# The mixer's triangular inverse: five levels on 32 by 32 blocks, the last level written out

## The chip, the cores and the metric

The kernel is one program on one core of a Trainium2 chip. The metric is the device time of one execution in microseconds, as the median of several. The core's engines work side by side and wait for each other through semaphores: TensorE (PE in the rows; PEld is its weight loads) multiplies into PSUM, which has 8 banks; VectorE (DVE) and ScalarE (ACT) read PSUM and write SBUF; GpSimd (POOL) and SyncE (SP) issue transfers here.

## The reference

The network is two blocks. The first has two layers, and in each a feed-forward part, a mixer of two branches and a second feed-forward part; the second block (attention with a context, pooling, experts) isn't touched. Branch A of the mixer is a linear recurrence, forward and backward in time over 256 positions, for 8 heads of width 64:

```python
def step(state, inp):
    r_t, w_t, k_t, v_t, kk_t, a_t = inp
    sa = jnp.einsum('bhvk,bhk->bhv', state, -kk_t)
    state = (state * w_t[:, :, None, :]
             + sa[..., None] * (kk_t * a_t)[:, :, None, :]
             + v_t[..., None] * k_t[:, :, None, :])
    y_t = jnp.einsum('bhvk,bhk->bhv', state, r_t)
    return state, y_t
```

Written for chunks of 64 positions, the steps of one chunk are a linear system: with L the strictly triangular 64 by 64 matrix of the products of the scaled `kk` rows, each head and chunk needs the inverse of (1 - L).

## The kernel before

`rwkv_tiles` does this for one layer. It runs over NT = 2 tiles of 128 positions, so four times in the program. A tile has two chunks of 64 (partitions 0 to 63 and 64 to 127) and two lanes, g = 0 forward and g = 1 backward; each lane has four of the eight PSUM banks. Heads are counted n = 0 to 7, the first four (e = 0) and the last four (e = 1) in different banks. Every engine has its own written-out instruction order; names such as `g3`, `x3` and `t3` are counts of semaphores that the order passes (`ON_PE`, `ON_DVE`), and for each step both lanes follow one another.

In a tile: PE forms cumulative decays (L1994, L1996), turns the scaled rows round (L2005), and forms the score matrices `s1` (L2016); DVE masks them. "natural" (L2025) is L in natural order, `akv` (L2031) a product that ACT copies, "across" (L2036) the transposed L of the last four heads. DVE builds `x` (identity plus the neighbouring entries of L) and `xT`, its transpose. These are inverses of 2 by 2 diagonal blocks. Each of the five levels doubles the blocks: PE multiplies L and `x` (L2048), DVE masks the result into `gm` (which keeps the part that joins two blocks), PE multiplies again for the addition to `x` (L2060) and to `xT` (L2065), DVE adds both. In the last level only `xT` is needed: L2070, and for the last four heads an identity product (L2074) that brings `xT` into the same PSUM bank. All are products of 64 by 64 matrices in fp32, on one of four quarters of PE's array: the rows are those of the operand's partitions, the columns those of the output's. `xT` and `gm` lie in the tile named `decays` in lane 0 and in `raw_weights` in lane 1, `x` in the tile named `inverse`.

Behind the levels follow the products with the inverse (L2083), the transition parts (L2093), the outputs (L2100, L2102) and the fresh state (L2111). `norm` puts small unrelated work on DVE between the levels. The next stage (`finish_mixers`) and its loads start behind the last tile.

Of the kernel before, what the change touches and what calls it, by code (L numbers as in the profile page):

```python
# [36 lines left out]
CH = 64  # L37
NPAIR = NHA // 2
# [21 lines left out]
def constant_table():  # L60
# [18 lines left out]
    parts["tri"] = np.stack([np.stack([b, u] * 2, 1) for b, u in ((cr < cc, cr <= cc), (cr > cc, cr >= cc))], 1)  # L79
    merge = []  # L80
    for g in range(2):
        for lv in range(6):
            b = 1 << lv
            later = (cr > cc) if g == 0 else (cr < cc)
            merge.append((cr // (2 * b) == cc // (2 * b)) & (cr // b != cc // b) & later)
    parts["merge"] = np.stack(merge, 1).reshape(P, 2, 6, CH)
# [1721 lines left out]
class Milestones:  # L1808
# [5 lines left out]
    def count(self, unit, name):  # L1814
# [5 lines left out]
                   + ["natural", "akv", "across"] + [f"{w}{n}" for n in LEVELS for w in ("g", "x", "t") if (w, n) != ("x", LEVELS[-1])]  # L1820
# [103 lines left out]
def rwkv_tiles(k, r, kk, kd, beta, v, sig, qT, move, fresh, y, norm):  # L1924
# [15 lines left out]
    across = {n: [chunks[(ch + n // NPAIR) % 2] for ch in range(2)] for n in range(NHA)}  # L1940
# [7 lines left out]
    with ExitStack() as c:  # L1948
        lanes = []
        for g in range(2):  # L1950
# [13 lines left out]
            x = k.sb("inverse", [P, NHA, CH], ctx=c)  # L1964
# [3 lines left out]
            xT, gm = (grid(ex[:, n, :], NHA, CH) for n in range(2))  # L1968
            akv, xa, u0 = ex[:, 2, :], ex[:, 3, :], m[:, R, :]
            lanes.append((ex, m, mT, s1, ends, x, dw, wc, xT, gm, akv, xa, u0))  # L1970

        with nc.Block() as block:
# [5 lines left out]
            def _(pe):  # L1978
                def wait_dve(g, j, name):
                    pe.wait_ge(on_dve[g], ON_DVE.count(j, name))  # L1980
# [4 lines left out]
                for j in range(NT):  # L1985

                    for g, (ex, m, mT, s1, ends, x, dw, wc, xT, gm, akv, xa, u0) in enumerate(lanes):
# [12 lines left out]
                    for g, (ex, m, mT, s1, ends, x, dw, wc, xT, gm, akv, xa, u0) in enumerate(lanes):  # L2000
# [8 lines left out]
                    for g, (ex, m, mT, s1, ends, x, dw, wc, xT, gm, akv, xa, u0) in enumerate(lanes):  # L2009
# [10 lines left out]
                    for g, (ex, m, mT, s1, ends, x, dw, wc, xT, gm, akv, xa, u0) in enumerate(lanes):  # L2020
# [13 lines left out]
                        for q in range(NPAIR):  # L2034
                            for ch, cs in enumerate(chunks):
                                last = nc.tensor.matmul(k.bank(4 * g + 1)[chunks[1 - ch], q * CH:q * CH + CH], mT[HA:, q, B, cs],  # L2036
                                                        mT[HA:, q, A, cs], start=True, stop=True)
                        last.then_inc(on_pe[g], 1)

                    for n in LEVELS:  # L2040
                        for g, (ex, m, mT, s1, ends, x, dw, wc, xT, gm, akv, xa, u0) in enumerate(lanes):
# [9 lines left out]
                        for g, (ex, m, mT, s1, ends, x, dw, wc, xT, gm, akv, xa, u0) in enumerate(lanes):  # L2051
                            wait_dve(g, j, f"g{n}")
                            if n > 1:

                                wait_dve(g, j, f"t{n - 1}")
# [1810 lines left out]
```

## Time and profile before

| | us |
|---|---|
| median of 3 runs (lowest, highest) | 3064.29 (3060.4, 3069.22) |
| span of the profiled execution | 3065.8 |
| PE busy, of the span | 2698.3 (88%) |
| DVE busy | 2115.4 (69%) |
| ACT busy | 1318.2 (43%) |
| GpSimd busy | 584.7 (19%) |
| first product L2025 to last L2111, four tiles | 47.1, 48.5, 49.1, 51.3 |

The span reaches from the first to the last instruction of the profiled execution; the view gives no other time of it. Busy shares are means over stages with different limits; what a change in one stage is worth is read from that stage.

### The profile page before, as it was taken

The numbers are of one execution on the slowest core, as the hardware profiler recorded it, in microseconds if no ns is written. First come the engines' busy times: TensorE is split into PE (matmuls) and PEld (weight loads), VectorE is DVE, ScalarE is ACT, GpSimd is POOL, SyncE is SP. The second block draws the span as 40 slices with busy tenths as digits, with TensorE's granted clock in tenths as the row PEclk, the third lists the DMA queues.
The fourth block names the chain that finished last, engine by engine and source line by source line (L and its number), as shares of the span: only waits on it lengthen the run. The fifth ranks groups of instructions, "written<-read, shape, count | busy, mean of one in ns | idle before, by whom it ended". The sixth has DMA issues, their size and how long they took to land. (4 is left out here: it accounts for less than half of the span.)

```text
span 3065.8 us, 45491 instructions
## 1 busy us (share of the span) xinstructions
PE 2698.3 (88%) x16982; PEld 1810.9 (59%) x16982; DVE 2115.4 (69%) x3898; ACT 1318.2 (43%) x2949; POOL 584.7 (19%) x516
## 2 busy tenths in 40 slices
PE   7999987999999997899989998877777998777776
PEld 6887775788788777778876754323222754223232
DVE  6765776785776677567645777777765777777764
ACT  5443444543543443344434354444443344444443
POOL 0000000000000000000000344444442345444442
PEclk9999999999999999899999999999999999999999
DMA  8855201696775520268653699999998799999997
GB/s 308 284 189 178 93 4 48 248 308 242 256 275 204 177 72 4 98 220 304 245 211 119 270 427 426 426 427 427 427 427 359 294 426 427 427 427 427 427 426 300
DMA packets 256877, 864.66 MB, mean 282 GB/s; under 512 B 15632, under 2 KB 139408, under 8 KB 184080
## 3 DMA queue, kind: packets, MB, share of 16 engines
q0 software_dynamic: 73728, 536.90, 41.6%
q1 hardware_dynamic: 182928, 324.85, 30.2%
q8 instruction: 134, 2.20, 0.3%
q14 instruction: 87, 0.71, 0.1%
HBM read 853.04 MB, written 8.65 MB: 281 GB/s over the span
## 5 line engine op out<-in xcount | busy, mean ns | idle before, releaser
L3659 POOL DMA_INDIRECT raw_weights<-peer_rows,expert_ids x208 | 235.7, 1133 | 2053.9 <-DVE expert_ids L152 1777.9
L3769 PE MATMUL banks<-raw_weights,diagonals 128*128 128x512 f32 x832 | 396.9, 618 | 92.5 <-ACT diagonals L185 92.5
L483 PE MATMUL banks<-weight_parts_hi,normedT_hi 128*128 128x512 f32 (+2 forms) x1152 | 454.4, 394 | 18.9 <-DVE weight_parts_lo L1446 7.2
L485 PE MATMUL banks<-weight_parts_hi,normedT_lo 128*128 128x512 f32 (+2 forms) x1152 | 442.8, 384 | 0.0
L484 PE MATMUL banks<-weight_parts_lo,normedT_hi 128*128 128x512 f32 (+2 forms) x1152 | 442.7, 384 | 0.0
L3769 PE MATMUL banks<-query_weights,diagonals 128*128 128x512 f32 x704 | 334.2, 613 | 68.9 <-ACT diagonals L185 68.3
L161 DVE CUSTOM_DVE_ANT_0 modulation<-raw_weights,normed 128x1024 f32<-128x1024 f32 x208 | 255.2, 1227 | 134.6 <-DMA raw_weights<-peer_rows,expert_ids 123.5
L3769 PEld LDWEIGHTS banks<-raw_weights,diagonals 128*128 128x128 f32 x832 | 152.5, 194 | 327.9 <-ACT diagonals L185 187.5
L185 ACT ACTIVATE gelu<-dots 128x1 f32<-128x1 f32 x512 | 102.4, 200 | 509.9 <-DVE dots L161 509.1
L3769 PE MATMUL banks<-modulation,diagonals 128*128 128x512 f32 x512 | 249.4, 623 | 63.1 <-ACT diagonals L185 63.0
L161 DVE CUSTOM_DVE_ANT_0 modulation<-query_weights,normed 128x1024 f32<-128x1024 f32 x176 | 216.0, 1227 | 112.8 <-DMA query_weights<-peer_rows,expert_ids 102.9
L3769 PEld LDWEIGHTS banks<-query_weights,diagonals 128*128 128x128 f32 x704 | 128.5, 193 | 266.5 <-ACT diagonals L185 150.0
L483 PEld LDWEIGHTS banks<-weight_parts_hi,normedT_hi 128*128 128x128 f32 x1152 | 218.9, 190 | 67.7 <-issue 20.2
L485 PEld LDWEIGHTS banks<-weight_parts_hi,normedT_lo 128*128 128x128 f32 x1152 | 218.6, 190 | 39.7
L3659 POOL DMA_INDIRECT query_weights<-peer_rows,expert_ids x176 | 199.8, 1135 | 219.4 <-PE banks L3769 201.4
L484 PEld LDWEIGHTS banks<-weight_parts_lo,normedT_hi 128*128 128x128 f32 x1152 | 219.0, 190 | 36.8 <-issue 1.3
L185 ACT ACTIVATE diagonals<-constants,coefficients 128x128 f32<-128x128 f32 x512 | 205.6, 402 | 40.4 <-PE banks L3769 3.8
L3769 PEld LDWEIGHTS banks<-modulation,diagonals 128*128 128x128 f32 x512 | 93.1, 193 | 211.7 <-ACT diagonals L185 129.8
L161 DVE CUSTOM_DVE_ANT_0 modulation<-modulation,normed 128x1024 f32<-128x1024 f32 x128 | 156.9, 1226 | 76.0 <-DMA modulation<-peer_rows,expert_ids 68.6
L1446 DVE TENSOR_TENSOR weight_parts_lo<-raw_weights,weight_parts_hi 128x4096 fp32r<-128x4096 f32 (+1 forms) x52 | 177.7, 3436 | 20.4 <-ACT weight_parts_hi L1384 20.4
L3659 POOL DMA_INDIRECT modulation<-peer_rows,expert_ids x128 | 149.0, 1164 | 173.7 <-PE banks L3769 163.5
L157 DVE SCALAR_TENSOR_TENSOR side_sums<-side_weights,conditions,side_sums 128x512 f32<-128x512 f32 x224 | 165.5, 751 | 15.9 <-issue 0.9
(407 smaller groups left out, 4494.2 us busy)
## 6 DMA issues: line engine op xcount, KB each, us to landing
raw_weights<-ffn_in SPq DMA_DIRECT2D x86, 1024.0 KB, 7.5
side_weights<-mod_tiles SPq DMA_DIRECT2D x48, 1024.0 KB, 5.4
raw_weights<-ffn_out SPq DMA_DIRECT2D x44, 1024.0 KB, 6.3
raw_weights<-w_in SPq DMA_DIRECT2D x28, 1024.0 KB, 5.0
query_weights<-peer_w_q SPq DMA_DIRECT2D x16, 1024.0 KB, 10.9
raw_weights<-w_in SPq DMA_DIRECT2D x10, 1536.0 KB, 6.6
raw_weights<-w_branch SPq DMA_DIRECT2D x8, 1024.0 KB, 7.4
raw_weights<-w_out SPq DMA_DIRECT2D x8, 1024.0 KB, 5.3
```

Source lines behind the costliest of these rows:

```text
L157: return self.nc.vector.scalar_tensor_tensor(out=out, in0=a, scalar=s, in1=b, op0=op0, op1=op1)
L161: return self.nc.vector.tensor_tensor_reduce(out=out, in0=a, in1=b, scale=1.0, scalar=0.0, op0=ALU.mult, op1=ALU.add, accum_out=total)
L185: return self.nc.scalar.activation(out, a, func, bias=bias, scale=scale, **kw)
L483: nc.tensor.matmul(out, lhs.hi, rhs.hi, start=start, stop=False)
L484: nc.tensor.matmul(out, lhs.hi, rhs.lo, start=False, stop=False)
L485: return nc.tensor.matmul(out, lhs.lo, rhs.hi, start=False, stop=stop)
L1446: nc.vector.tensor_tensor(parts.lo[:, t % 2, cs], w_in.raw(k, t, t % 2)[:, cs], parts.hi[:, t % 2, cs].bitcast(F32), ALU.subtract).then_in ...
L3659: nc.gpsimd.indirect_dma_start(out=ring.rows(g), out_offset=None, in_=table, in_offset=bass.IndirectOffsetOnAxis(ap=ids[:, n, t:t + 1], ax ...
L3769: last = nc.tensor.matmul(k.bank(2 * j + half), diag[:, g % DIAGS, :], ring.rows(g)[:, D + half * BANK:D + (half + 1) * BANK], start=t == ...
```

## The change

Levels 1 to 4 leave the two off-diagonal 32 by 32 blocks of each 64 by 64 inverse empty, so the change keeps `x`, `xT` and `gm` packed: only the 32 by 32 diagonal blocks, four blocks down the partitions and 32 columns a head. The products of these levels become products of 32 by 32 blocks. DVE's steps work on 256 instead of 512 elements a partition. The transposed L is now formed by products for all heads, together with the natural one. The last level is written out: one product for the joining block of each chunk, then placements of `xT`'s blocks in a full 64 by 64 grid by products with halves of an identity (`halves`), then the second product into the free corner, and one DVE copy to `full`. The mask table has five levels of 32 columns instead of six of 64.

```diff
-            xT, gm = (grid(ex[:, n, :], NHA, CH) for n in range(2))
+            xT, gm = (grid(ex[:, 0, n * NHA * SUB:(n + 1) * NHA * SUB], NHA, SUB) for n in range(2))
+            full = grid(ex[:, 1, :], NHA, CH)
...
                         for q in range(NPAIR):
-                            for cs, (e, ks) in corners:
-                                last = nc.tensor.matmul(k.bank(4 * g + 2 * e)[cs, q * CH:q * CH + CH], mT[ks, q, A, cs],
-                                                        mT[ks, q, B, cs], start=True, stop=True)
+                            for ts in subs:
+                                for e in range(2):
+                                    nc.tensor.matmul(k.bank(4 * g + 2 * e)[ts, q * SUB:q * SUB + SUB],
+                                                     mT[chunks[e], q, A, ts], mT[chunks[e], q, B, ts], start=True, stop=True)
+                        for q in range(NPAIR):
+                            for b, ts in enumerate(subs):
+                                for e in range(2):
+                                    at = (NPAIR + q) * SUB
+                                    last = nc.tensor.matmul(k.bank(4 * g + 2 * e)[moved[e][b], at:at + SUB],
+                                                            mT[chunks[e], q, B, ts], mT[chunks[e], q, A, ts], start=True, stop=True)
...
                             for h in by_turns:
-                                for cs, to in zip(chunks, across[h]):
-                                    last = nc.tensor.matmul(k.bank(4 * g + 2 + h // NPAIR)[to, h % NPAIR * CH:h % NPAIR * CH + CH],
-                                                            s1[cs, h, 0, :], x[cs, h, :], start=True, stop=True)
+                                e, at = h // NPAIR, h % NPAIR * SUB
+                                for b, ts in enumerate(subs):
+                                    within = slice(b % 2 * SUB, b % 2 * SUB + SUB)
+                                    last = nc.tensor.matmul(k.bank(4 * g + 2 + e)[moved[e][b], at:at + SUB],
+                                                            s1[ts, h, 0, within], x[ts, h, :], start=True, stop=True)
...
+                            for h in by_turns:
+                                e, at = h // NPAIR, (NPAIR + h % NPAIR) * SUB
+                                for ts, to in zip(subs, moved[e]):
+                                    last = nc.tensor.matmul(k.bank(4 * g + 2 + e)[ts, at:at + SUB], xT[to, h, :], gm[to, h, :],
+                                                            start=True, stop=True)
                             last.then_inc(on_pe[g], 1)
...
+                            for h in by_turns:
+                                for to in subs:
+                                    last = nc.tensor.matmul(k.bank(4 * g + 1)[to, h * SUB:h * SUB + SUB], gm[to, h, :], xT[to, h, :],
+                                                            start=True, stop=True)
+                            last.then_inc(on_pe[g], 1)
...
+                        wait_dve(g, j, f"t{LEVELS[-1] - 1}")
+                        for h in by_turns:
+                            e, at = h // NPAIR, h % NPAIR * CH
+                            for ch, cs in enumerate(chunks):
+                                to = chunks[ch ^ e]
+                                for w in range(2):
+                                    nc.tensor.matmul(k.bank(4 * g + e)[cs, at + w * SUB:at + w * SUB + SUB],
+                                                     C("halves")[to, w, :], xT[to, h, :], start=True, stop=True)
+                        wait_dve(g, j, f"g{LEVELS[-1]}")
+                        for h in by_turns:
+                            e, at = h // NPAIR, h % NPAIR * CH
+                            for first in (g, 2 + g):
+                                then = first ^ 1
+                                to = moved[e][then]
+                                last = nc.tensor.matmul(k.bank(4 * g + e)[subs[first], at + then % 2 * SUB:at + then % 2 * SUB + SUB],
+                                                        gm[to, h, :], xT[to, h, :], start=True, stop=True)
+                        last.then_inc(on_pe[g], 1)
...
-                                o.add(xT[:, 0:NPAIR], xT[:, 0:NPAIR], k.bank(4 * g + 1, NPAIR, CH))
-                                o.copy(xT[:, NPAIR:], k.bank(4 * g + 3, NPAIR, CH), free=True)
-                                dve.drain()
-                                dve.sem_inc(on_dve[g], 1)
+                                o.copy(full.rearrange("p (e q) n -> p e (q n)", e=2), k.ps[:, 4 * g:4 * g + 2, 0:NPAIR * CH],
+                                       free=True).then_inc(on_dve[g], 1)
```

On PE one level reads so before (level 3 of the first tile; each row is a run of equal products, with their size and number, and a count here is of fp32 products):

```order
L2048 MATMUL banks<-inverse,scores 64x64 x16
L2048 MATMUL banks<-inverse,raw_weights 64x64 x16
L2060 MATMUL banks<-decays 64x64 x16
L2065 MATMUL banks<-decays 64x64 x16
L2060 MATMUL banks<-raw_weights 64x64 x16
L2065 MATMUL banks<-raw_weights 64x64 x16
```

and so in the change, at the same place:

```order
L2058 MATMUL banks<-inverse,scores 32x32 x32
L2058 MATMUL banks<-inverse,raw_weights 32x32 x32
L2066 MATMUL banks<-decays 32x32 x32
L2071 MATMUL banks<-decays 32x32 x32
L2066 MATMUL banks<-raw_weights 32x32 x32
L2071 MATMUL banks<-raw_weights 32x32 x32
```

The order of the groups stays; each group has twice the products, of a quarter of the outputs. The last level on PE before, lane 0 to the first rows of lane 1 (the two lines alternate head by head):

```order
L2048 MATMUL banks<-inverse,scores 64x64 x16
L2048 MATMUL banks<-inverse,raw_weights 64x64 x16
L2070 MATMUL banks<-decays 64x64 x4
L2074 MATMUL banks<-decays,constants 64x64 x2
...
L2070 MATMUL banks<-raw_weights 64x64 x4
```

and in the change:

```order
L2081 MATMUL banks<-inverse,scores 32x32 x16
L2081 MATMUL banks<-inverse,raw_weights 32x32 x16
L2092 MATMUL banks<-decays,constants 64x32 x32
L2100 MATMUL banks<-decays 32x32 x16
L2092 MATMUL banks<-raw_weights,constants 64x32 x32
L2100 MATMUL banks<-raw_weights 32x32 x16
```

Here the placements (L2092) come ahead of the second product (L2100); of both there were 24 products a lane before and are 48 now. On DVE one level reads so before:

```order
L138 TENSOR_TENSOR decays<-banks,constants 128x512
L138 TENSOR_TENSOR raw_weights<-banks,constants 128x512
L138 TENSOR_TENSOR inverse<-inverse,banks 128x512
L138 TENSOR_TENSOR decays<-decays,banks 128x512
L138 TENSOR_TENSOR inverse<-inverse,banks 128x512
L138 TENSOR_TENSOR raw_weights<-raw_weights,banks 128x512
```

and in the change:

```order
L142 TENSOR_TENSOR decays<-banks,constants 128x256
L142 TENSOR_TENSOR raw_weights<-banks,constants 128x256
L142 TENSOR_TENSOR inverse<-inverse,banks 128x256
L142 TENSOR_TENSOR decays<-decays,banks 128x256
L142 TENSOR_TENSOR inverse<-inverse,banks 128x256
L142 TENSOR_TENSOR raw_weights<-raw_weights,banks 128x256
```

Nothing moved there; the sizes are halved. In all, PE's program has 13327 products instead of 11279.

## Rows read from the trace of the kernel before

**Rows 1.** The page: busy time, transfers, and the queue of kind "instruction" (packets, MB, share).
```profile
PE 2698.3 (88%) x16982; PEld 1810.9 (59%) x16982; DVE 2115.4 (69%) x3898; ACT 1318.2 (43%) x2949; POOL 584.7 (19%) x516
...
DMA packets 256877, 864.66 MB, mean 282 GB/s; under 512 B 15632, under 2 KB 139408, under 8 KB 184080
...
q8 instruction: 134, 2.20, 0.3%
```

**Rows 2.** Windows, L2025 to L2070: length, busy (records) of PE, PEld, DVE, ACT, POOL; clock; DMA.
```profile
373.40:403.00 29.60, 23.31 (x1000) 22.10 (x992) 25.94 (x52) 13.96 (x69) 0.00 (x0) 0.94 0.02 5
435.70:469.70 34.00, 23.53 (x1004) 22.18 (x994) 29.61 (x51) 8.82 (x34) 0.00 (x0) 0.95 0.02 4
1131.00:1162.30 31.30, 24.02 (x1002) 22.41 (x992) 26.07 (x54) 14.05 (x70) 0.00 (x0) 0.95 0.02 5
1195.60:1229.90 34.30, 24.61 (x1002) 23.54 (x992) 29.57 (x51) 8.82 (x34) 0.00 (x0) 0.90 0.02 4
sum 129.20, PE 95.47 PEld 90.24 DVE 111.20 ACT 45.65 POOL 0.00; mean PE 23.87 PEld 22.56 DVE 27.80 ACT 11.41 POOL 0.00
```

**Rows 3.** Windows from L2070 to the last L2111: the first of four, and their sum.
```profile
403.00:420.20 17.20, 14.39 (x609) 13.63 (x610) 9.67 (x18) 0.00 (x0) 0.00 (x0) 1.00 0.02 4
...
sum 68.70, PE 57.27 PEld 54.53 DVE 38.55 ACT 0.00 POOL 0.00; mean PE 14.32 PEld 13.63 DVE 9.64 ACT 0.00 POOL 0.00
```

**Rows 4.** Waits of PE in the whole run: us in total, times, longest.
```profile
PE banks L2060 <- DVE decays L138: 24.8, 16, 2.7
```

**Rows 5.** PE's timeline, first tile: start, length, group, and the idle time before it.
```profile
401.56 0.62 PE L2048 MATMUL banks<-inverse,scores 64*64 64x64 f32 x27 [0.65 <-issue]
...
416.00 0.28 PE L2111 MATMUL banks<-scaled,ends 64*64 64x64 f32 x3 [0.43 <-issue]
...
419.45 0.28 PE L2111 MATMUL banks<-raw_weights,ends 64*64 64x64 f32 x3 [0.43 <-issue]
```

**Rows 6.** Windows cut at PE's restarts: five of layer 0, seven of layer 1.
```profile
401.50:405.30 3.80, 2.65 (x127) 2.38 (x127) 2.48 (x6) 0.89 (x2) 0.00 (x0) 1.00 0.02 4
...
409.05:412.50 3.45, 2.54 (x128) 2.40 (x128) 2.46 (x4) 0.00 (x0) 0.00 (x0) 1.00 0.02 5
412.50:415.95 3.45, 3.02 (x128) 2.88 (x128) 1.98 (x3) 0.00 (x0) 0.00 (x0) 1.00 0.02 5
...
sum 17.90, PE 14.79 PEld 13.96 DVE 10.81 ACT 0.89 POOL 0.00; mean PE 2.96 PEld 2.79 DVE 2.16 ACT 0.18 POOL 0.00
...
1149.40:1153.35 3.95, 2.78 (x127) 2.50 (x127) 3.29 (x8) 3.18 (x19) 0.00 (x0) 1.00 0.03 6
...
sum 25.90, PE 20.28 PEld 19.00 DVE 18.22 ACT 9.29 POOL 0.00; mean PE 2.90 PEld 2.71 DVE 2.60 ACT 1.33 POOL 0.00
```

**Rows 7.** DMA from 409 to 421 us: GB/s in 40 slices of 0.3 us, and the queue.
```profile
GB/s 0 0 0 55 0 0 0 0 0 0 0 0 0 0 0 55 0 0 0 0 0 0 0 0 0 0 0 55 0 0 0 0 0 0 0 0 0 0 55 0
...
q8 instruction: 4, 0.07, 2.0%
```

**Rows 8.** PE's timeline: level 4 of the first tile, and one wait of the second.
```profile
397.77 0.69 PE L2060 MATMUL banks<-decays 64*64 64x64 f32 x32 [0.68 <-DVE decays L138]
398.29 1.04 PE L2065 MATMUL banks<-decays 64*64 64x64 f32 x30
399.12 0.27 PE L2060 MATMUL banks<-raw_weights 64*64 64x64 f32 x2
...
400.62 0.28 PE L2048 MATMUL banks<-inverse,scores 64*64 64x64 f32 x4
...
450.97 0.69 PE L2060 MATMUL banks<-decays 64*64 64x64 f32 x32 [2.65 <-DVE decays L138]
```

**Rows 9.** DVE's timeline in the first tile: steps of 512 and of 256 elements.
```profile
373.44 2.47 DVE L138 TENSOR_TENSOR raw_weights<-banks,constants 128x512 f32<-128x512 f32 x4
...
375.83 0.75 DVE L138 TENSOR_TENSOR inverse<-banks,constants 128x256 f32<-128x256 f32 x2
...
398.60 0.69 DVE L138 TENSOR_TENSOR inverse<-inverse,banks 128x512 f32<-128x512 f32 x1 [0.29 <-PE banks L2060]
```

More of the change, by code:

```diff
@@ L37 @@
 CH = 64
+SUB = 32
 NPAIR = NHA // 2
@@ L1985, in _ @@
                 for j in range(NT):
[L1987 removed]
+                    for g, (ex, m, mT, s1, ends, x, dw, wc, xT, gm, full, akv, xa, u0) in enumerate(lanes):
                         bank = [k.bank(4 * g + b) for b in range(4)]
@@ L1998, in _ @@
                         last.then_inc(on_pe[g], 1)
-                    for g, (ex, m, mT, s1, ends, x, dw, wc, xT, gm, akv, xa, u0) in enumerate(lanes):
+                    for g, (ex, m, mT, s1, ends, x, dw, wc, xT, gm, full, akv, xa, u0) in enumerate(lanes):
                         wait_act(g, j, "chunk")
@@ L2007, in _ @@
                             last.then_inc(on_pe[g], 1)
-                    for g, (ex, m, mT, s1, ends, x, dw, wc, xT, gm, akv, xa, u0) in enumerate(lanes):
+                    for g, (ex, m, mT, s1, ends, x, dw, wc, xT, gm, full, akv, xa, u0) in enumerate(lanes):
                         wait_act(g, j, "turn3")
@@ L2033, in _ @@
                         last.then_inc(on_pe[g], 1)
[L2034 to L2041, printed above, removed]
+                    for n in LEVELS[:-1]:
+                        for g, (ex, m, mT, s1, ends, x, dw, wc, xT, gm, full, akv, xa, u0) in enumerate(lanes):
                             if n == 1:
@@ new lines, in _ @@
+                            last.then_inc(on_pe[g], 1)
+                            for h in by_turns:
[3 more added lines that the diff above has]
+                            last.then_inc(on_pe[g], 1)
+                    for g, (ex, m, mT, s1, ends, x, dw, wc, xT, gm, full, akv, xa, u0) in enumerate(lanes):
+                        wait_dve(g, j, f"x{LEVELS[-1] - 1}")
+                        for h in by_turns:
+                            e, at = h // NPAIR, h % NPAIR * SUB
+                            for first in (g, 2 + g):
+                                then = first ^ 1
+                                last = nc.tensor.matmul(k.bank(4 * g + 2 + e)[moved[e][then], at:at + SUB],
+                                                        s1[subs[first], h, 0, then % 2 * SUB:then % 2 * SUB + SUB],
+                                                        x[subs[first], h, :], start=True, stop=True)
+                        last.then_inc(on_pe[g], 1)
@@ L2079, in _ @@
+                    for g, (ex, m, mT, s1, ends, x, dw, wc, xT, gm, full, akv, xa, u0) in enumerate(lanes):
                         wait_dve(g, j, f"t{LEVELS[-1]}")
@@ L2095, in _ @@
                         last.then_inc(on_pe[g], 1)
-                    for g, (ex, m, mT, s1, ends, x, dw, wc, xT, gm, akv, xa, u0) in enumerate(lanes):
+                    for g, (ex, m, mT, s1, ends, x, dw, wc, xT, gm, full, akv, xa, u0) in enumerate(lanes):
                         wait_dve(g, j, "u0")
@@ L2118, in _ @@
                 for j in range(NT):
-                    for g, (ex, m, mT, s1, ends, x, dw, wc, xT, gm, akv, xa, u0) in enumerate(lanes):
+                    for g, (ex, m, mT, s1, ends, x, dw, wc, xT, gm, full, akv, xa, u0) in enumerate(lanes):
                         if j:
@@ L2171, in _ @@
                         last.then_inc(on_dve[g], 1)
-                    for g, (ex, m, mT, s1, ends, x, dw, wc, xT, gm, akv, xa, u0) in enumerate(lanes):
+                    for g, (ex, m, mT, s1, ends, x, dw, wc, xT, gm, full, akv, xa, u0) in enumerate(lanes):
                         for b in (0, 2, 1, 3):
@@ L2216, in _ @@
                             norm.dve_products(o, n)
-                    for g, (ex, m, mT, s1, ends, x, dw, wc, xT, gm, akv, xa, u0) in enumerate(lanes):
+                    for g, (ex, m, mT, s1, ends, x, dw, wc, xT, gm, full, akv, xa, u0) in enumerate(lanes):
                         wait_pe(g, j, "xa")
```

105 lines of the change are left out of this document (45 added, 60 removed).

## The prediction, made before the changed kernel had run

> **What bounds the kernel now.** I read the page first: TensorE (PE) has a matmul in flight for 88% of it and VectorE (DVE) is busy for 69% [rows 1]. That says nothing yet of the stage which the change touches. The mixer's tiles run four times (two layers, two tiles of 128 positions each), so I then read the windows of these four stretches. From the first product of the inverse (L2025) to the first product of its last level's second half (L2070) the four take 29.6, 34.0, 31.3 and 34.3 us, 129.2 us in all, each with about 1000 matmul records [rows 2]. From there to the tile's last product (L2111) they take 68.7 us in all, with 608 or 609 records each [rows 3]. Hardly anything is transferred in them (DMA share 0.02), and GpSimd does nothing (0.00 busy).
>
> The chain of waits then gives two things that stop PE in these stretches. One is plain: the product with `gm` (L2060) waits for DVE's masks, 24.8 us over 16 waits [rows 4]. The other carries no engine's name. In PE's timeline the stream stops in the middle of a group of equal matmuls, which wait for no semaphore, and goes on 0.4 to 0.7 us later ("issue"): at 401.56, 416.00, 419.45 and more [rows 5]. I cut the windows at these restarts. Each piece then holds 127 or 128 matmuls and as many weight loads, which is 256 instructions, whatever they compute; five pieces in layer 0 take 17.9 us and seven in layer 1 take 25.9 us, which is 43.8 / 12 = 3.65 us a piece, from 3.45 to 3.95 [rows 6]. The DMA view shows who paces this: queue q8, "instruction", moves 134 packets and 2.20 MB in the whole run, 16 KB each, and 2 x 16982 PE instructions are 253 a packet [rows 1]. Between 409 and 421 us it moves 4 packets, and they come at even distances of 11 or 12 slices of 0.3 us, between PE's restarts [rows 7]. So PE's own instructions are streamed in blocks of 256, one block at a time, and a block takes about 3.65 us to be replaced. Two pieces tell that the time is the fetch's and not the array's: with 2.40 us of weight loads the piece takes 3.45 us, and with 2.88 us also 3.45 [rows 6]. The buffer is short: blocks follow the fetches one for one, and the first stall, at 401.56, comes although the 1000 records before it took 29.6 us, which is slower (3.79 us for 128) than blocks arrive [rows 2, 5].
>
> So the second part of each tile is bound by instruction supply now: 608 records are 4.75 blocks, 68.7 / 4 / 4.75 = 3.62 us each, the fetch's own pace. The first part is close to that bound: 1000 records are 7.8 blocks, 28.5 us at 3.65, against 29.6 to 34.3 measured.
>
> **The change, part by part.** All counts are matmul records, two for each fp32 product of the listing (a group of 16 products shows as x32, [rows 8]), and each comes with one weight load.
> - *Levels 1 to 4.* Per level and lane three groups of 16 products on 64x64 tiles become three groups of 32 products on 32x32 tiles. Both lanes: 192 records a level become 384; four levels: 768 become 1536.
> - *Before the levels.* The products for `x` (16 a lane) and for `xT` (8) become 32 and 32: both lanes, 96 records become 256. The `akv` products stay (64).
> - *Last level's first product.* 16 a lane before and after (64 records).
> - These are all of the first part: 992 records become 1920, that is 15 blocks of 128 for 7.75.
> - *Last level's second half.* 16 products and 8 identity products a lane become 32 placements and 16 products: 96 records become 192. With the 512 unchanged records behind it the second part goes from 608 to 704, 5.5 blocks.
> - *VectorE.* The elementwise steps of a level work on 256 elements a partition instead of 512. Two such steps of 256 take 0.75 us together, four of 512 take 2.47 us [rows 9], so one costs 0.37 instead of 0.62 us. Six a level save 1.5 us of DVE a level. The three steps that build `full` become one copy of 512 elements. I cost all this at nothing: what hides it is PE's stall. If that cover were gone the saving would count, which is the first rival.
> - *PE's own time.* A group of 32 records on 64x64 tiles starts its successor after 0.52 us (L2060) or 0.83 us (L2065) [rows 8]. For 64 records on 32x32 tiles there is no row. Below: half the columns a record and twice the tiles in use, 0.26 and 0.42. Above: the same time a record as now, 1.04 and 1.66. A level of the change (L2058, L2066, L2071, each for two lanes) is then 1.9 to 7.5 us of PE. On its ring come two DVE steps (0.8 us), two hand-overs of some 0.3 us (the wait in the row at 398.60, [rows 9]) and DVE's side work, up to 2.0 us (L2060 waited 2.65 us in tile 1 and 0.68 us where DVE had nothing else, [rows 8]): at most 10.9 us. Its three blocks take 3 x 3.65 = 10.95 us to arrive. So even the upper bound does not reach over the fetch, and I take no PE time on top.
> - *Constants.* The table is 288 columns a partition smaller, 0.15 MB once at the start; at the 282 GB/s that the run moves on average [rows 1] that is 0.5 us at most, and I take 0.
>
> Sum. First part: 15 blocks, less the part of one that lies ready when the stretch begins. That credit is between 0 and 1 block; I take a half, since PE's pace just before it is as near to the fetch's as behind it. 14.5 x 3.65 = 52.9 us a tile, 211.7 us for four, against 129.2: **+82.5 us**. Second part: 5.5 x 3.65 = 20.1, 80.3 for four, against 68.7: **+11.6 us**. Nothing runs beside these stretches that could take the loss: the transfers for the next stage are issued behind them. Together +94 us. Against the profiled execution (its span 3065.8 us, which is all that the view gives, 1.5 us over the median 3064.29 and inside 3060.4 to 3069.22) that is 3160; against the median **3158 us**.
>
> Bounds. Lower: the shortest piece seen, 3.45 us, and a whole block of credit: 14 x 3.45 x 4 = 193.2 and 5.5 x 3.45 x 4 = 75.9, together 269.1 - 197.9 = +71, so 3135. Upper: the longest piece, 3.95, and no credit: 15 x 3.95 x 4 = 237 and 86.9, +126, so 3190.
>
> **A rule against this.** The row says that PE stalls at the end of each block of 256 instructions, 3.65 us apart [rows 6]. The Trainium skill (Runtime: NRT & Kernel Launch, section Instruction fetch mechanics) gives the same block, 16 KiB or 256 instructions, but says that fetching it is "mostly hidden", and that PE holds 2048 instructions. By that page eight blocks would lie ready at a tile's start, and the estimate would be (20.5 - 8) x 3.65 = 46 us a tile instead of 49.5 now, about 3050. The trace agrees on the block's size and not on the rest: were eight blocks stored, the 7.8 of the first part would have been there before the stall at 401.56. What a deep store would do to this kernel is part of rival 1.
>
> **The rivals.**
> 1. *Faster: instruction supply is no limit, because blocks come sooner when asked sooner or because enough of them lie ready at a tile's start, and the levels run at the pace of PE and DVE.* A level is now a ring: `tadd` of lane 1, `gm` of lane 0, then four PE groups (2.85 us from 397.77 to 400.62, [rows 8]). With smaller steps two DVE steps give 0.25 us each and the PE groups up to 1.4 us: up to 1.9 us a level and 31 us over 16 levels; half to all of it gives 3033 to 3049. It decides if a block arrives in less than 197.9 / 4 / 20 = 2.47 us. For it speaks that PE waits for DVE at all [rows 4], so supply is not always last; against it that no piece is under 3.45 us [rows 6]. The Trainium skill (TensorEngine Tiling (Array Packing), section Overview) promises up to four times for 32-wide tiles; no row here shows one. Chance 5%.
> 2. *No change*, if the gain of rival 1 and a milder stall meet, at 2.3 to 2.6 us a block (3055 to 3073). Chance 3%.
> 3. *A smaller loss*: the unseen short blocks (1 us of work each) let the next fetch be asked for sooner, so that a block takes 2.8 to 3.4 us: 20 x 3.0 x 4 = 240, +42, so 3075 to 3130. The equal times at 2.40 and 2.88 us of work speak against it. Chance 7%.
> 4. *A larger loss*: PE now rests for most of each block. In the four first parts the granted clock is 0.94, 0.95, 0.95 and 0.90, the lowest where the waits are longest [rows 2], so it falls from 2.4 to 1.2 GHz for moments there, after PE has waited for DVE. If it stays low into the second part, whose 2.9 us of work a block [rows 6] would become 5.8, each block loses 2.1 us: two blocks a tile are +17, so 3175 to 3215. Chance 10%, half of it above my range.
> 5. The forecast itself, 3135 to 3190: 75%.
>
> **How the numbers follow.** The likeliest case gives 3158. The range takes in its bounds and a little of rivals 3 and 4: 3125 to 3195. A measurement of this kernel tells some 0.3% (9 us) from no change. Faster: rival 1, 5%. Within 0.3%: 3%. Slower: the rest, 92%.
>
> **What would show it.** Right: q8 moves 166 packets instead of 134; windows cut at restarts in the levels still hold 128 matmuls and take about 3.65 us, with some 1 to 2 us of weight loads in them instead of 2.4 to 2.9; the waits of L2066 for DVE are nearly gone and "issue" stands in their place; the first parts take 51 to 55 us, the second ones 20; the busy shares of PE and DVE in these stretches fall. Wrong: pieces of 128 matmuls in the levels under 2.5 us, or fewer than 160 packets on q8 (then the small products need fewer instructions than I count), or PE groups on 32x32 tiles that take over 1.8 us each, in which case the array itself is the limit and the loss is larger.

## The result and the profile after

The changed kernel takes 3198.2 us (median of 4 runs, 3192.55 to 3204.55), the kernel before 3063.8 in the same comparison (4 runs, 3060.4 to 3069.22). The ratio is 1.0429, 95% interval 1.0413 to 1.0446: slower by 134 us. Forecast were 3158 us and a range of 3125 to 3195, so the sign came as said, and so did the main mechanism, PE's waits for its own instructions; the size lies 40 us off, 3 us outside the range. The largest part of that comes from a term that the prediction had put at nothing, the size of the constants' table. The profiled execution of the changed kernel has a span of 3202.7 us, 136.9 more than before's 3065.8.

The page after: busy time, granted clock, data rate by slice, and the instruction queue, to be read against [rows 1].

```profile
span 3202.7 us, 53603 instructions
PE 2746.7 (86%) x21078; PEld 1843.7 (58%) x21078; DVE 2078.0 (65%) x3874; ACT 1318.0 (41%) x2949; POOL 592.5 (19%) x516
...
PEclk9999876999999996679999999999999999999999
...
GB/s 297 283 186 175 63 4 43 132 313 271 238 300 197 177 82 4 9 148 248 283 229 118 181 411 421 421 421 421 421 421 397 246 421 421 421 422 421 421 419 294
...
q8 instruction: 166, 2.72, 0.4%
```

PE has 4096 more matmul records, and queue q8 moves 166 packets, to the packet the number of the prediction. Windows from the tile's first product of the inverse (L2032) to the first placement (L2092), the stretches of [rows 2]:

```profile
375.40:429.65 54.25, 26.77 (x1924) 24.82 (x1920) 16.62 (x46) 13.72 (x68) 0.00 (x0) 0.55 0.02 5
466.30:520.65 54.35, 26.88 (x1924) 24.90 (x1920) 19.70 (x45) 8.81 (x34) 0.00 (x0) 0.57 0.02 5
1185.70:1241.40 55.70, 27.59 (x1924) 25.36 (x1920) 16.68 (x46) 13.72 (x68) 0.00 (x0) 0.54 0.02 5
1279.50:1334.35 54.85, 26.40 (x1926) 24.02 (x1920) 19.72 (x45) 8.81 (x34) 0.00 (x0) 0.59 0.02 4
sum 219.15, PE 107.64 PEld 99.11 DVE 72.72 ACT 45.05 POOL 0.00; mean PE 26.91 PEld 24.78 DVE 18.18 ACT 11.26 POOL 0.00
```

Windows from there to the last product (L2137), as [rows 3]: the first, the last and the sum.

```profile
429.65:450.55 20.90, 19.13 (x714) 18.28 (x705) 9.97 (x17) 0.23 (x1) 0.00 (x0) 0.77 0.02 4
...
1334.35:1357.50 23.15, 20.49 (x714) 19.51 (x704) 10.15 (x16) 0.00 (x0) 0.00 (x0) 0.72 0.02 5
sum 88.50, PE 78.62 PEld 74.92 DVE 40.48 ACT 0.55 POOL 0.00; mean PE 19.66 PEld 18.73 DVE 10.12 ACT 0.14 POOL 0.00
```

PE works for 26.9 of the 54.8 us that a first part now takes, and its clock, 0.90 to 0.95 before, is 0.54 to 0.59. VectorE went down from 27.8 to 18.2 us a tile, and nobody gains by it. PE's timeline inside the levels: only the rows at which the stream goes on after a stop.

```profile
390.89 0.49 PE L2071 MATMUL banks<-decays 32*32 32x32 f32 x21 [2.35 <-issue]
...
394.62 0.50 PE L2071 MATMUL banks<-raw_weights 32*32 32x32 f32 x21 [1.99 <-issue]
...
398.62 0.39 PE L2058 MATMUL banks<-inverse,raw_weights 32*32 32x32 f32 x21 [2.37 <-issue]
...
402.35 0.49 PE L2071 MATMUL banks<-decays 32*32 32x32 f32 x21 [2.07 <-issue]
...
406.35 0.50 PE L2071 MATMUL banks<-raw_weights 32*32 32x32 f32 x21 [2.26 <-issue]
...
410.35 0.39 PE L2058 MATMUL banks<-inverse,raw_weights 32*32 32x32 f32 x21 [2.37 <-issue]
...
413.81 0.49 PE L2071 MATMUL banks<-decays 32*32 32x32 f32 x21 [1.80 <-issue]
```

The stops no longer stand at a wait for another engine: 128 records run in about 1.7 us, then PE has nothing for 1.8 to 2.4 us, whatever product stands there. From the first of these restarts to the last there are six pieces in 22.92 us, 3.82 each (3.46 to 4.00). All four first parts have 52 such pieces between two restarts, 3.79 us each (3.45 to 4.22). The waits of the whole run agree: the product with `gm` (L2066), which waited 24.8 us for VectorE before [rows 4], has no row any more, and "issue" stands at its neighbours.

```profile
PE banks L2071 <- issue: 65.8, 32, 2.3
PE banks L2058 <- issue: 32.1, 16, 2.4
...
PE banks L2044 <- issue: 7.0, 4, 2.0
PE banks L2032 <- issue: 6.5, 5, 1.8
```

**Where the 136.9 us of the profile went.** The first parts take 219.15 us for 129.2, which is 90.0; the second parts 88.5 for 68.7, which is 19.8. So 110 us arise in the four tiles, for the 94 forecast. The other 27 us were not forecast at all. Most of them can be read from the data rates. In the long stage at the end, in which the experts' weights are gathered, before's slices show 426 and 427 GB/s and after's 421. A window of 300 us well inside that stage, of the kernel before and then of after:

```profile
1900.00:2200.00 300.00, 235.35 (x491) 90.12 (x490) 224.87 (x544) 133.68 (x396) 139.30 (x119) 0.97 1.01 427
```

```profile
2000.00:2300.00 300.00, 240.13 (x492) 92.56 (x492) 222.09 (x549) 133.12 (x392) 140.15 (x118) 0.95 1.01 421
```

The DMA share is 1.01 in both and the work of the engines is the same; only the rate fell. The gathering queue moves 536.90 MB (the row stands under the kernel pad40 below; packets and MB are the same in every kernel): 1257 us at 427 GB/s, 1275 at 421, so 18 us. The issues of these transfers give the stage itself (the last two numbers of each row are the first and the last start), before and then after:

```profile
L3659 POOL DMA_INDIRECT raw_weights<-peer_rows,expert_ids x208: 932/938/1972, 1709.2 to 3026.0; - x104
L3659 POOL DMA_INDIRECT modulation<-peer_rows,expert_ids x128: 932/938/1968, 1714.3 to 3030.9; - x128
```

```profile
L3682 POOL DMA_INDIRECT raw_weights<-peer_rows,expert_ids x208: 932/938/1965, 1825.9 to 3162.6; - x104
L3682 POOL DMA_INDIRECT modulation<-peer_rows,expert_ids x128: 932/938/1989, 1831.0 to 3167.6; - x128
```

From the first issue to the last it is 1321.7 us before and 1341.7 after, 20 us more. Some 7 us are left, most of them between the last tile and the gathering.

### The profile page after: what moved, and what is told of

The parts are those of the page before. It is cut to its first block and busy times, and to the rows that moved or that the text cites. A ratio compares the mean times of both kernels' runs of the same rounds, so it can differ in the third digit from the quotient of the medians.

```text
span 3202.7 us, 53603 instructions
## 1 busy us (share of the span) xinstructions
PE 2746.7 (86%) x21078; PEld 1843.7 (58%) x21078; DVE 2078.0 (65%) x3874; ACT 1318.0 (41%) x2949; POOL 592.5 (19%) x516
## 3 DMA queue, kind: packets, MB, share of 16 engines
q0 software_dynamic: 73728, 536.90, 40.4%
## 5 line engine op out<-in xcount | busy, mean ns | idle before, releaser
L3682 POOL DMA_INDIRECT query_weights<-peer_rows,expert_ids x176 | 207.9, 1181 | 224.2 <-PE banks L3792 208.4
```

Source lines behind the costliest of these rows:

```text
L3682: nc.gpsimd.indirect_dma_start(out=ring.rows(g), out_offset=None, in_=table, in_offset=bass.IndirectOffsetOnAxis(ap=ids[:, n, t:t + 1], ax ...
```

## The experiments

Three questions were open. Is the stall really a matter of the number of instructions, and not of the columns, the tile size or the clock? What made the second parts dearer than 3.65 us a block? And why does a stage slow down that the change doesn't touch? Before's median stood at 3063.7 to 3064.8 us in all of these comparisons.

Below, a first part goes from the first product of the inverse to the last level's second half, a second part from there to the tile's last product, and both are sums over the four tiles of the kernel's profiled execution; "a block" is 128 matmul records. Before has 129.2 and 67.4 us in this count (cut at the records' own times), after 219.2 and 87.5.

**pairs: half the products, the same columns.** After, where the products of levels 1 to 4 take the columns of two heads with the first head's weights. The second head's own product is left out: its place gets its columns with the first head's weights. The rest is computed as in after.

```
-    last = nc.tensor.matmul(k.bank(...)[moved[e][b], at:at + SUB], s1[ts, h, 0, within], x[ts, h, :], ...)
+    last = nc.tensor.matmul(k.bank(...)[moved[e][b], at:at + 2 * SUB], s1[ts, h, 0, within], x[ts, h:h + 2, :], ...)
```

> The changed kernel, but in levels 1 to 4 each product takes the columns of two heads with the weights of the first (so the second head's result is not the reference's): the same 32 by 32 tiles and the same columns through the array, the same DVE steps, but half the products, 192 records a level instead of 384. Theory (instruction supply): six blocks fewer a tile, 22 to 24 us a tile at 3.75 to 4.0 us a block, so 90 to 96 us less than the changed kernel's 3198, about 3105 us, with first parts of 31 to 34 us and 142 packets. Rival (the array is slow on 32 by 32 tiles or on changing between tile sizes, or DVE's and PE's hand-overs are the limit): the columns and hand-overs are unchanged, so less than 30 us is saved, above 3165 us.

It took 3110.34 us (3109.73 to 3111.22), ratio 1.0147 (1.0126 to 1.0167), with 142 packets on q8. Windows of its first parts:

```profile
375.01:406.69 31.68, 20.87 (x1156) 18.43 (x1152) 16.52 (x45) 13.71 (x68) 0.00 (x0) 0.74 0.02 5
...
1213.16:1245.19 32.03, 23.49 (x1157) 20.61 (x1153) 19.45 (x45) 8.81 (x34) 0.00 (x0) 0.60 0.02 5
sum 126.18, PE 86.49 PEld 76.09 DVE 71.95 ACT 45.05 POOL 0.00; mean PE 21.62 PEld 19.02 DVE 17.99 ACT 11.26 POOL 0.00
```

768 records fewer a tile are 6 blocks, and the first parts fell by 93 us, 3.88 a block. With the same columns, tile size and VectorE work the time followed the number of instructions. (PE's busy time fell too, by 21 us; but after had PE idle for 111.5 of its 219.15 us, so that was not what it waited for.) The second parts, whose instructions are after's, stayed at 86.4.

**tiny: one-column products added to before.** The opposite test: before, with a product of one column beside each 64x64 product of levels 1 to 4.

```
+                def tiny(g, cs, h, a, b):
+                    nc.tensor.matmul(k.bank(4 * g)[cs, h:h + 1], a, b, start=True, stop=True)
...
+                                        tiny(g, cs, h, s1[cs, h, 0, :], x[cs, h, 0:1])
```

> The kernel before, with one more product of one column beside each 64 by 64 product of levels 1 to 4 (its result is written to a bank that nobody reads): 384 more products a tile, 768 more matmul records, 1536 more instructions, all on 64 by 64 tiles, with DVE's work unchanged. Theory (instruction supply): six more blocks of 128 records a tile, so first parts of about 50 us instead of 29.6 to 34.3, pieces of 128 records every 3.7 to 3.8 us, 158 packets on the instruction queue, and about +71 us in all, 3135 us; no loss in the gather stage. Rival (products on 32 by 32 tiles, or changes between tile sizes, are slow on the array): there are none here, a product of one column costs little beside one of 64, and the time stays under 3085 us.

It took 3230.08 us (3225.52 to 3233.53), ratio 1.0531 (1.0509 to 1.0553), and neither theory had said that. Its packets, 158, are those expected. But PE isn't waiting there. Three windows of 4 us from before to inside the levels:

```profile
378.00:382.00 4.00, 3.85 (x160) 3.74 (x155) 3.85 (x8) 0.58 (x1) 0.00 (x0) 1.00 0.02 4
382.00:386.00 4.00, 3.81 (x85) 3.77 (x86) 2.79 (x6) 0.00 (x0) 0.00 (x0) 0.53 0.02 4
...
390.00:394.00 4.00, 4.00 (x86) 4.00 (x86) 0.69 (x1) 0.00 (x0) 0.00 (x0) 0.50 0.00 0
```

PE and its weight load are busy for 4.00 of 4.00 us with 86 records, where the supply gives 128 in 3.65: the array is the limit, at a granted clock of 0.50, which is 1.2 GHz. The added products sit between pairs on the same quarters of the array, and the clock fell although PE was busy for 3.85 and 3.81 of the 4 us around the fall. So tiny doesn't test the supply, and its 165 us say nothing of the change. What it does show is that a busy PE can be granted the lower clock.

**warm: is it the clock?** After, with the larger pad tile of the kernel shift128 (below), and a 128x128 product of 256 columns ahead of each group of level products.

```
+                def warm(g, j):
+                    nc.tensor.matmul(k.bank(4 * g)[:, 0:2 * P], C("ident"), v[:, j, 0:2 * P], start=True, stop=True)
...
+                            warm(g, j)
                             for h in by_turns:
```

> After, with the pad of 56 floats, and one extra product of 128x128 by 256 columns ahead of each group of level products (24 a tile, 48 matmul records), into a bank that is free there; it keeps the array at work between the stalls. Theory: the stalls let the clock fall, and the low clock is carried into the second parts (21.9 us each against 16.9 before) and the finish stage. If the extra columns bring the clock back: second parts about 704/608 x 16.85 = 19.5 us each, 9 us less in all, the finish stage up to 7 us less, and the extra 48 records a tile cost 0.375 blocks x 3.75 x 4 = 6 us: 3160 us, 10 less than shift128. If the clock plays no part outside the first parts: 6 us more, 3176 us. If the granted clock in the first parts stays at 0.6 or lower, the kernel says nothing on either.

It took 3171.31 us (3167.15 to 3172.2), ratio 1.0348 (1.0332 to 1.0363), as much as shift128, its own base (3170.32). The windows of its first parts:

```profile
373.29:427.97 54.68, 41.40 (x1973) 29.77 (x1969) 17.18 (x46) 13.95 (x69) 0.00 (x0) 0.94 0.02 5
463.27:517.13 53.86, 41.31 (x1973) 29.58 (x1969) 20.70 (x46) 8.81 (x34) 0.00 (x0) 0.92 0.02 5
...
sum 219.51, PE 175.32 PEld 124.37 DVE 75.19 ACT 45.29 POOL 0.00; mean PE 43.83 PEld 31.09 DVE 18.80 ACT 11.32 POOL 0.00
```

This answers one question and bears on another. In the first parts the clock is back at 0.79 to 0.94, PE is busy for 43.8 us a tile instead of 26.7, and the time isn't shorter: it went from shift128's 213.4 to 219.5 us, 6.1 more, where 48 records a tile at 3.75 us a block make 5.6. The stalls are the supply's, at either clock, and 17 us of PE work a tile fit into them unseen. (The 6.1 us by themselves are no measurement of a block's price: the first parts take 219.2, 213.4 and 209.9 us in after, shift128 and wide, with the same instructions.) The second parts fell from 87.8 to 78.2 us with the same instructions, 9.6 less, where 9 had been expected of the clock. Here are the four of warm:

```profile
427.97:447.31 19.34, 17.42 (x712) 16.85 (x704) 9.40 (x15) 0.00 (x0) 0.00 (x0) 0.82 0.02 6
517.13:536.71 19.58, 18.18 (x707) 17.62 (x704) 9.16 (x15) 0.00 (x0) 0.00 (x0) 0.79 0.02 5
1234.83:1255.18 20.35, 15.66 (x708) 14.93 (x704) 10.10 (x19) 0.32 (x2) 0.00 (x0) 0.98 0.02 4
1327.59:1346.51 18.92, 17.78 (x708) 17.23 (x704) 9.30 (x16) 0.00 (x0) 0.00 (x0) 0.82 0.02 6
```

Shift128 has a granted clock of 0.74 to 0.80 there. But tile by tile the gain doesn't follow the clock: the third, at 0.98, is the longest of warm's four, and with 5.5 blocks in 20.35 us it is what the supply alone allows. So that the clock made the second parts dearer is likely, and how much of the 9.6 us is its share isn't shown. The third part of the expectation, up to 7 us back in the finish stage, did not come: outside the tiles warm's profile is some 5 us longer than shift128's. The whole time, 3171, lies between the 3160 expected of the clock and the 3176 without it, so the answer rests on the windows.

**wide: the placements in 8 products a lane for 32.** After with the same larger pad; the columns stay.

```
-    nc.tensor.matmul(k.bank(4 * g + e)[cs, at + w * SUB:at + w * SUB + SUB], C("halves")[to, w, :], xT[to, h, :], ...)
+    nc.tensor.matmul(k.bank(4 * g + e, NPAIR, CH)[cs, :, w * SUB:w * SUB + SUB],
+                     C("halves")[to, w, :], xT[to, e * NPAIR:e * NPAIR + NPAIR, :], ...)
```

> After, with the pad of 56 floats as in the kernel shift128, and the placement products of the last level written eight to a lane, of four heads' columns each (64x128), where there were 32 (64x32). The columns are the same; 48 products a tile fewer, that is 96 matmul records of the 128 that came between two stalls. If these instructions are paid as a supply (3.75 us a block of 128 records): 0.75 x 3.75 = 2.8 us a tile, 11 us in all, so 3159 us against the 3170 of shift128, and about 3 packets of the queue q8 fewer. If the placements are bound by the array at the half clock (the first 12 us of the second parts have a granted clock of 0.50 with PE busy all the time), the columns count and the time stays within 3 us of 3170.

It took 3155.99 us (3154.33 to 3162.58), ratio 1.0308 (1.0291 to 1.0325), 14 us under shift128 where 11 had been worked out, and q8 moves 163 packets. The second parts went from 87.8 to 72.1 us. That is 15.7 for 3 blocks, more than the 11 of their supply; the columns are the same, so with them probably went time of the array at the half clock too, and the two aren't told apart here. Its first parts, in which nothing changed, are 3.6 us shorter than shift128's too, so that some us of the 15.7 may be chance.

**shift128: the place of the buffers.** After, with nothing changed but the pad tile behind the constants. The constants' table became 288 columns smaller by the change, and all buffers behind it moved, those of the experts' weights to a place 128 bytes off in units of 256. This moves them by 128 bytes again:

```
-        self.sb("to_the_next_64_bytes", [P, 24])
+        self.sb("to_the_next_64_bytes", [P, 56])
```

> The changed kernel with 128 bytes a partition more of padding ahead of the large weight buffer, so that its address has the same remainder modulo 256 as before the change (the smaller constant table had moved it by 1152 bytes). Theory A (placement in SBUF slows the gathers of the last stage, where 8 KB packets take 309 to 321 ns instead of 309): the rate there goes from 421 back to 427 GB/s and the time falls by some 20 us, to 3178. Theory B (something else of the changed program, such as where the tables lie in HBM): no change, 3192 to 3205, rate 421.

It took 3170.32 us (3168.43 to 3172.53), ratio 1.0342 (1.0321 to 1.0364): 28 us less than after, for 20 expected. Its window in the gathering stage:

```profile
2000.00:2300.00 300.00, 235.58 (x491) 90.45 (x491) 223.46 (x540) 133.53 (x395) 135.87 (x119) 0.97 1.01 427
```

The rate is back at 427 GB/s. From its first issue to its last the gathering takes 1324.8 us for after's 1341.7, 17 less. The first parts are shorter too, 213.4 us for 219.2, so a block costs 3.68 us for 3.78 (14.5 of them a tile), and so is the stretch between the last tile and the gathering, by 8 us; why, no run here tells.

**pad40: the same in the kernel before.** Its pad tile 40 floats for 24, so all moves by 64 bytes.

> Before, with the pad tile 40 floats a partition where there were 24: all that lies behind it moves by 64 bytes, nothing else changes. Shift128 gave back 28 us by moving after's tiles by 128 bytes. If the experts' transfers are slower whenever their buffers do not start at a multiple of 256 bytes from where before had them, this kernel loses about what after lost there: 421 GB/s in the gathering stage, about 3084 us. If only the half of that distance (128 bytes) matters, or the loss was some other property of after, it stays at 3065 us and 427 GB/s.

It took 3087.98 us (3086.31 to 3094.16, 5 runs), ratio 1.0082 (1.0067 to 1.0096): 24 us slower than before, with not one instruction changed. The same window in the gathering stage, and the gathering queue on its page:

```profile
1900.00:2200.00 300.00, 235.61 (x485) 89.69 (x485) 219.30 (x535) 133.45 (x392) 135.12 (x117) 0.97 1.01 421
...
q0 software_dynamic: 73728, 536.90, 41.9%
```

From its first issue to its last the gathering takes 1341.7 us, as in after. Its tiles take no longer than before's (128.0 and 65.8 us), so the loss is all outside them. An unrelated side effect of the change, the size of a table, is thereby shown to cost 17 to 20 us in the gathering stage, and 24 to 28 us by the whole times, of the change's 134.

**merged, best, best2: the other way.** If instructions are the currency, before can be made faster by having fewer. In merged the last level's 8 identity products a lane are 2 (one for four heads), and the products of `xT` with the two operands, 32 a lane, are 16 with both side by side. Best also takes the products of `xa` by the scores and by `ends` together. In best2 VectorE writes the operand that this needs while it waits for PE anyway.

```
-                                for cs in chunks:
-                                    last = nc.tensor.matmul(k.bank(4 * g + b)[cs, cols[h]], xT[cs, n, :], src[cs, cols[h]], ...)
+                            for cs in chunks:
+                                last = nc.tensor.matmul(k.bank(4 * g + n // NPAIR, NPAIR, 2, CH)[cs, n % NPAIR], xT[cs, n, :],
+                                                        m[cs, A:B + 1:2, cols[h]], ...)
...
-    last = nc.tensor.matmul(out, xa[cs, cols[h]], ends[cs, 0, cols[h]] if part else s1[cs, n, 1, :], ...)
+    last = nc.tensor.matmul(k.bank(4 * g + 2 + chunks.index(cs), 2, NPAIR, CH)[ks, :, q], xa[cs, cols[h]],
+                            s1[cs, n, 1:3, :], ...)
```

> The kernel before with fewer, wider products and the same result: the identity products of the last level as 2 instead of 8 a lane, and the products of the inverse with the scaled rows and with akv as one product of 128 columns instead of two of 64 (16 instead of 32 a lane). 44 products fewer a tile, 88 records, 0.69 blocks; the same columns through the array, DVE's two copies with strided sides. Theory (instruction supply): 2.5 us a tile, 10 us in all, 3054 us, with the second parts shorter by 2.5 us each and 131 packets. Rival (array and DVE set the pace): no change, 3060 to 3070, or slightly slower because the copies to SBUF wait for both products.

> Merged, with one more pair of products made one: the products of xa by the scores and by the first half of ends take both as one moving operand (the scaled decays are written beside the scores), 32 products a tile fewer. Merged had the second parts partly bound by the supply: its 12 products a lane fewer gave 6 us in all. If the supply is still what the second part waits for in half of its time, another 0.5 blocks x 3.75 x 4 / 2 = 4 us less: 3055 us. If the supply no longer binds the second parts, or the moved multiplication on VectorE (about 0.7 us a lane, where the first parts have VectorE busy for 27.8 of 32.3 us) takes it back: 3059 us or a little over.

> Best, with the two moved multiplications (the scaled decays beside the scores) not at the start of the levels but at the end, where VectorE waits for the products of full by the scaled operands. In best they lengthened the first parts by what they took (VectorE busy 29.0 us a tile against 27.8, first parts 135.4 us in all against merged's 129.0), and the shorter second parts (53.1 against 58.4) only paid for that. If VectorE's place is all that was wrong: first parts back to 129, second parts 53 to 55, so 4 to 6 us under merged and about 10 under before: 3054 us. If the multiplications now stand in the way there (0.6 us each, two a tile, ahead of the copies that TensorE waits for), the second parts come back to 58 and the time is merged's or best's, 3059 to 3061 us.

Merged took 3058.87 us (3056.57 to 3065.58, 10 runs), ratio 0.9987 (0.9976 to 0.9998); best 3060.59 (3052.08 to 3065.89, 11 runs), 0.9984 (0.9973 to 0.9995); best2 3054.25 (3049.64 to 3060.8, 5 runs), 0.9965 (0.9952 to 0.9979). Expected were 3054, 3055 and 3054 us: merged and best missed theirs by 5 and 6 us, best2 met it. The second parts, 67.4 us before, take 58.4, 53.1 and 54.4. Best's first parts grew from merged's 129.0 to 135.4, since VectorE, near its limit there, had the multiplications on top; in best2 they are 129.9. The windows of best2's second parts:

```profile
404.65:419.43 14.78, 13.51 (x456) 12.58 (x456) 10.48 (x19) 0.00 (x0) 0.00 (x0) 1.00 0.02 4
...
1220.64:1233.98 13.34, 13.28 (x456) 12.70 (x456) 10.38 (x18) 0.00 (x0) 0.00 (x0) 1.00 0.02 4
sum 54.44, PE 52.96 PEld 50.38 DVE 41.89 ACT 0.00 POOL 0.00; mean PE 13.24 PEld 12.59 DVE 10.47 ACT 0.00 POOL 0.00
```

456 records a tile for 608 are 1.19 blocks fewer, and 13.0 us less over four tiles, 2.7 a block: a little under the supply's price, since the wider products leave PE busy for 13.2 of 13.6 us and the array comes near as second limit. Best2 is 10 us faster than before, by the median and by its interval (0.21% to 0.48%).

## Why the prediction was right and where it was wrong

- **What bounds the kernel.** Right. PE waits for its own instructions, block by block; pairs took 6 blocks a tile away and got 3.88 us for each, with the same columns, and warm put 17 us more work a tile and a higher clock into the stalls without making the first parts shorter.
- **The counts.** Right: 166 packets, 1920 and 704 records a tile, and the waits of L2066 gone.
- **First parts, +82.5 forecast, +90.0 measured.** The step "14.5 x 3.65" had the right number of blocks and a price a little low: 219.15 / 4 / 14.5 = 3.78 us, and the 52 pieces measured one by one have 3.79. In shift128 it is 3.68, in wide 3.62. So the mean price moves within the bounds given (3.45 to 3.95), from kernel to kernel with the same instructions, for a reason that no run shows.
- **Second parts, +11.6 forecast, +19.8 measured.** This is the step "5.5 x 3.65 = 20.1": it took the supply alone. Rival 4 had named what was probably missing, a clock that stays low into the second part. Warm agrees with it: with the clock up in the first parts they cost 9.6 us less. Windows of 3 us from the start of after's first second part:

```profile
429.65:432.65 3.00, 2.27 (x71) 2.13 (x64) 0.82 (x3) 0.23 (x1) 0.00 (x0) 0.50 0.00 0
432.65:435.65 3.00, 3.00 (x119) 2.81 (x120) 0.69 (x1) 0.00 (x0) 0.00 (x0) 0.50 0.02 5
435.65:438.65 3.00, 3.00 (x82) 2.94 (x75) 1.68 (x3) 0.00 (x0) 0.00 (x0) 0.50 0.04 8
438.65:441.65 3.00, 3.00 (x114) 3.00 (x114) 1.62 (x4) 0.00 (x0) 0.00 (x0) 0.89 0.02 5
441.65:444.65 3.00, 2.84 (x150) 2.70 (x144) 2.71 (x5) 0.00 (x0) 0.00 (x0) 1.00 0.02 5
```

  The clock is 0.50 for the first 9 us, and from the second row on PE is busy all the time; so here the array at 1.2 GHz (half of the full clock) is the limit, and the supply only after. I priced this rival at two blocks a tile, 17 us; it is at most about 9.6, and I gave it 10% although each block of the forecast itself had PE rest for half of it. It belonged into the sum. The prediction's reading that the clock was "the lowest where the waits are longest" doesn't hold for [rows 2] as a whole: PE rested for 10.5 us at 0.95 and for 9.7 at 0.90.
- **"Constants. ... I take 0."** This step failed, and it made the largest part of the error. I costed the smaller table by the bytes that it no longer moves, and didn't ask what lies behind it. The buffers moved by an amount that isn't a multiple of 256 bytes, and the gathering stage, the longest of the kernel, went from 427 to 421 GB/s and took 20 us more. Shift128 took 28 us back and lies at 3170, inside the range; pad40 made before 24 us slower by nothing else.
- **The rest.** Of the 27 us outside the tiles 20 are the gathering's. The other 7 are not settled. I had thought of the low clock, but shift128 has it too and runs from the last tile to the gathering as before does, and warm, with the clock up, doesn't gain there. Nor is it the place of the buffers alone: from the last tile to the first gather it is 462.5 us before, 468.6 in after and 460.5 in shift128, but 465.7 in wide, which has shift128's places. One wait in that stretch, for the weights `attn_in_w`, is 3.7 us before and 5.6 after, but 5.6 in merged too, which isn't slower; so a few us there differ from kernel to kernel, for a reason that no run shows.
- **A sum in rival 3.** Blocks of 2.8 to 3.4 us give 224 and 272 us for 20 of them in four tiles, so 3090 to 3138 us and not 3075 to 3130. Nothing hangs on it.
- **The rule against this.** By the page of the Trainium skill (Runtime: NRT & Kernel Launch, section Instruction fetch mechanics) fetching is "mostly hidden". The trace disagrees for this stage: 2 us of each 3.8 are a wait for it. It agrees with the block of 256 instructions. Rivals 1 to 3 fell with the same rows: of the 52 pieces none is under 3.45 us.

## What to carry to other kernels

Before a product is split into smaller tiles, count the instructions that PE then gets in that stretch and divide by 128 records: where a block's work is shorter than what a block took to arrive here, 3.7 us, smaller tiles cost time however well they fill the array, and fewer and wider products are the way to a gain. When such a stall leaves PE idle for half of the time, put the stretch behind it at the lower clock into the sum. And when a tile or table changes its size, look where the buffers behind it now begin, above all those of the stage that is bound by DMA: a pad tile tests it in one run.

## What the runs showed of the hardware

- The place of a buffer in on-chip memory changes the rate of the transfers into it: 427 GB/s in before, shift128 and the six kernels with the places of one or the other, 421 in after (128 bytes off), pairs (as after) and pad40 (64 bytes off), each for the whole of a stage of 1320 to 1340 us. Shift128's buffers lie 1024 bytes from before's; that 256 bytes is the step that counts was not tried, nor which of the buffers it hangs on.
- Instruction blocks come every 3.6 to 3.9 us on average, in after's first parts in pieces of 3.45 to 4.22 us; the average is the same whether PE works for 27 us of a first part or for 44.
- The granted clock fell to 0.50 in two ways: where PE rested for 2 of each 3.8 us (after), and where it was busy for 3.8 of 4 us and more but with products of one column between the others (tiny). With products of 256 columns, three to a level and lane, it was back at 1.00 in the midst of the stalls (warm), though not at once and not throughout: warm's first parts have 0.79 to 0.94.
